# First stage of a decoder layer: another order of chunks, sums, scaling and loads

**Profiler page.** One profiled execution on the slowest core, in us unless ns is written; L12 is line 12 of the kernel. 1 busy time (PEld: TensorE's weight loads), 2 busy tenths in 40 slices (PEclk: granted clock), 3 DMA queues, 4 the chain that ended last, 5 costly groups with the idle time before them and its releaser, 6 DMA issues.

```text
span 669.2 us, 11143 instructions; the slowest of 8 cores (661.3 to 669.2 us)
## 1 busy us (share of the span) xinstructions
PE 615.1 (92%) x4378; PEld 565.6 (85%) x4378; DVE 296.1 (44%) x652; ACT 235.0 (35%) x515; POOL 235.9 (35%) x228
## 2 busy tenths in 40 slices
PE   0378999999997998999999999899999999999995
PEld 0368898788897987888999988789999999999993
DVE  5887411555455316677761111235443324333333
ACT  3334203433332315566551111113244124444443
POOL 2753432422036055766754210041200131445442
PEclk9989999999998998999999999999999999999998
DMA  8255116311001013012002033497769999998000
GB/s 245 91 142 207 32 65 208 138 34 45 18 1 64 1 67 127 32 33 65 32 1 64 6 120 126 103 291 239 224 201 317 334 329 340 335 323 315 1 1 31
DMA packets 25731, 89.50 MB, mean 134 GB/s; under 512 B 2968, under 2 KB 3992, under 8 KB 25680
## 3 DMA queue, kind: packets, MB, share of 16 engines
q1 hardware_dynamic: 25680, 88.80, 41.0%
HBM read 88.24 MB, written 0.54 MB: 133 GB/s over the span
## 4 chain that ended last, share of the span: by engine, by line
PE 81%; DVE 10%; ACT 3%; DMA 2%; issue 2%; POOL 1%; SPq 0%; DVEq 0%; ACTq 0%; POOLq 0%
PE ps L1470 26%; PE ps L393 16%; PE ps L395 16%; PE ps L394 16%; DVE xr L1363 4%; DMA da_lg<-in_flip 1%; PE ps L1558 1%; PE ps L1568 1%; PE ps L1704 1%; DMA xr<-in_x 1%; DVE W L1110 1%; DVE sb_e L1294 1%; POOL W L731 1%; DVE hT L1370 1%; PE ps L1714 1%
## 5 line engine op out<-in xcount | busy, mean ns | idle before, releaser
L393 PE MATMUL ps<-W,hT 128*128 128x256 f32 x384 | 113.4, 295 | 23.0 <-DVE hT L1370 23.0
L394 PE MATMUL ps<-W,hT 128*128 128x256 f32 x384 | 110.5, 288 | 0.0
L395 PE MATMUL ps<-W,hT 128*128 128x256 f32 x384 | 110.4, 288 | 0.0
L393 PEld LDWEIGHTS ps<-W,hT 128*128 128x128 f32 x384 | 75.1, 196 | 25.2 <-issue 24.8
L393 PE MATMUL ps<-hT,W 128*128 128x512 f32 x192 | 77.6, 404 | 0.0
L395 PE MATMUL ps<-hT,W 128*128 128x512 f32 x192 | 76.6, 399 | 0.0
L394 PE MATMUL ps<-hT,W 128*128 128x512 f32 x192 | 76.5, 398 | 0.0
L394 PEld LDWEIGHTS ps<-W,hT 128*128 128x128 f32 x384 | 74.9, 195 | 0.4 <-issue 0.2
L395 PEld LDWEIGHTS ps<-W,hT 128*128 128x128 f32 x384 | 74.7, 195 | 0.0
L721 POOL TENSOR_SCALAR W<-raw 128x1024 fp32r<-128x1024 f32 x22 | 23.8, 1082 | 122.7 <-PE ps L395 103.3
L1470 PEld LDWEIGHTS ps<-h_own,raw 128*128 128x128 f32 x480 | 56.3, 191 | 3.3 <-issue 2.7
(11 more groups left out here) (303 smaller groups left out, 1330.3 us busy)
## 6 DMA issues: line engine op xcount, KB each, us to landing
raw<-in_weights SPq DMA_DIRECT2D x82, 512.0 KB, 8.7
raw_w<-in_weights SPq DMA_DIRECT2D x35, 512.0 KB, 10.4
raw_k<-in_weights SPq DMA_DIRECT2D x23, 512.0 KB, 13.0
xr<-in_x SPq DMA_DIRECT2D x8, 512.0 KB, 6.0
raw_a<-in_weights SPq DMA_DIRECT2D x8, 512.0 KB, 13.4
da_bias<-bias_rows SPq DMA_DIRECT2D x4, 448.0 KB, 8.9
raw_v<-in_weights SPq DMA_DIRECT2D x2, 512.0 KB, 13.6
sb_mask_raw<-in_sb_masks SPq DMA_DIRECT2D x1, 580.0 KB, 5.8
```

Of the source, the lines that this page charges most:

```text
L393: eng.matmul(out, a_hi, b_hi, start=start, stop=False, skip_group_check=True)
L394: eng.matmul(out, a_hi, b_lo, start=False, stop=False, skip_group_check=True)
L395: return eng.matmul(out, a_lo, b_hi, start=False, stop=stop, skip_group_check=True)
```

**Timings so far.**

| what | value |
|---|---|
| median of 3 runs | 672.69 us (671.07 to 672.74) |
| the profiled execution's own time | 671.15 us |
| its span, on the slowest core (core 1) | 669.2 us |
| spans of the eight cores | 661.3 to 669.2 us |
| PE (TensorE matmul) busy | 615.1 us, 92% |
| DVE (VectorE) busy | 296.1 us, 44% |
| ACT (ScalarE) busy | 235.0 us, 35% |
| POOL (GpSimd) busy | 235.9 us, 35% |
| of the chain that ended last | PE 81%, DVE 10%, ACT 3%, DMA 2% |
| VectorE's scaling by the norm, 64 instructions (L1363) | 34.6 us, 611 ns each |

**Reference program.**

```python
def _rmsnorm(x, w):
    xf = x.astype(jnp.float32)
    y = xf * lax.rsqrt(jnp.mean(xf * xf, axis=-1, keepdims=True) + RMS_EPS)
    return (y * w.astype(jnp.float32)).astype(x.dtype)
...
    h = _rmsnorm(x, attn_norm_w[l])              # x: (1, 1024, 1024)
    (hq, hf, hi, hg, sq, sk, sv, dq, dk, dv, gate_logits) = _split_cols(h @ w_in[l])
    y_a = hgrn2_mixer(hq, hf, hi, hg, lb_all[l], hgrn_onorm_w[l]).astype(x.dtype) @ w_hgrn_out[l]
    ...
    x = x + ((g_a * y_a + g_b * y_b + g_c * y_c) @ w_out[l]).astype(x.dtype)
    x = x + conv_glu_ffn(_rmsnorm(x, ffn_norm_w[l]), w_up[l], conv_w[l], conv_b[l], w_down[l]).astype(x.dtype)
    return _rmsnorm(x, final_norm_w)
```

**Change tried.**

- Products: both halves of the value columns are computed for each chunk, in chunk order, instead of the second half lagging.
- Order: chunk 0 goes through squares, sum, root, the splits of weight units 0 and 1, and norm, before the squares of chunk 1. A new step `add` is apart from `sq`; `root` and `norm` of chunk q + 2 stand between the two halves of chunk q.
- Sums: eight blocks of squares are added pairwise to two, by VectorE for chunks 0 to 2 and by GpSimd from chunk 3 on (before: VectorE by one reduction for chunks 0 and 1, GpSimd by three additions for the others). TensorE adds the last two blocks by two matmuls into the same bank.
- Scaling: instead of eight instructions on 128 columns each, VectorE multiplies 1024 columns by the norm weight in the step `add`, and 1024 columns by the reciprocal root in the step `root`.
- The high part of the fourth weight unit is made by GpSimd instead of ScalarE. The step `rows` stands at chunk 6.
- Loads: chunk 0, the small constants, weight units 0 and 1, chunk 1, units 2 and 3, chunks 2 to 4; the identity matrix comes last.

```diff
     for q in range(CHUNKS):
-        add("V", (HG, 0, q), ("in", W_IN["hv"]))
-        if q % 2:
-            add("V", (HG, 1, q // 2), ("in", W_IN["hv"] + 2))
-    for q in range(CHUNKS // 2, NT):
-        add("V", (HG, 1, q), ("in", W_IN["hv"] + 2))
+        for half in range(2):
+            add("V", (HG, half, q), ("in", W_IN["hv"] + 2 * half))
...
-    order.extend([("sq", 0), ("sum", 0), ("sq", 1), ("root", 0), ("sum", 1)] + first_splits[:4])
-    order.extend([("sq", 2), ("root", 1), ("norm", 0)])
+    order.extend([("sq", 0), ("add", 0), ("hi", 0), ("hi", 1), ("sum", 0), ("root", 0), ("lo", 0), ("lo", 1), ("norm", 0),
+                  ("sq", 1), ("add", 1), ("hi", 2), ("lo", 2), ("hi", 3)])
...
+        if q == 0:
+            run(halves[0], [(2, ("sum", 1))])
+            order.extend([("root", 1), ("sq", 2), ("lo", 3), ("norm", 1), ("add", 2), ("sq", 3), ("add", 3), ("own",)])
+            run(halves[1])
+            continue
         if q + 3 < CHUNKS:
-            order.append(("sq", q + 3))
+            order.extend([("sq", q + 3), ("add", q + 3)])
+        first = [(1, ("sum", 2)), (2, ("root", 2)), (2, ("norm", 2)), (6, ("sum", 3))] if q == 1 else []
+        run(halves[0], first or [(1, ("sum", q + 2))] * (q + 2 < CHUNKS) + [(4, ("rows",))] * (q == ROWS_AT))
         if q + 2 < CHUNKS:
-            order.append(("root", q + 2))
+            order.extend([("root", q + 2), ("norm", q + 2)])
+        run(halves[1])
...
             load_x(0)
-            for dst, src in ((ident[:], dram["ident"]), (small[:, 0:2 * KT + 6], dram["small"])):
-                sp.dma_start(dst, src).then_inc(s["const_in"], 16)
-            load_x(1)
+            sp.dma_start(small[:, 0:2 * KT + 6], dram["small"]).then_inc(s["const_in"], 16)
             load_unit(0)
             load_unit(1)
-            load_x(2)
-            load_x(3)
+            load_x(1)
             load_unit(2)
             load_unit(3)
-            for q in range(4, X_SLOTS):
+            for q in range(2, X_SLOTS):
                 load_x(q)
...
-                    dve.tensor_reduce(sq_sum[:, q % 2], sq[:, q % 2].rearrange("p k t -> p t k"), AX.X,
-                                      ALU.add).then_inc(s["sq_sum_ok"], 1)
+                    if q < SUMS_DVE:
+                        dve.tensor_tensor(squares[:, 0:4], squares[:, 0:4], squares[:, 4:8], ALU.add).then_inc(s["sq_half_dve"], 1)
+                        dve.wait_ge(s["sq_half_dve"], q + 1)
+                        dve.tensor_tensor(squares[:, 0:PARTIAL], squares[:, 0:PARTIAL], squares[:, PARTIAL:2 * PARTIAL],
+                                          ALU.add).then_inc(s["sq_sum_ok"], 1)
...
+                    dve.tensor_tensor(x_q[:], x_q[:], small[:, 0:KT].rearrange("p (k o) -> p k o", o=1).to_broadcast([P, KT, CHUNK]),
+                                      ALU.mult).then_inc(s["xw_ok"], 1)
...
-                    for kt in range(KT):
-                        y = dve.scalar_tensor_tensor(out=xr[q % X_SLOTS][:, kt], in0=xr[q % X_SLOTS][:, kt], scalar=normw[:, 0, kt:kt + 1],
-                                                     in1=rstd[:, q % 2], op0=ALU.mult, op1=ALU.mult)
-                    y.then_inc(s["y_ok"], 1)
+                    dve.tensor_tensor(x_q[:], x_q[:], rstd[:, q % 2:q % 2 + 1].to_broadcast([P, KT, CHUNK]),
+                                      ALU.mult).then_inc(s["y_ok"], 1)
...
-                    pe.matmul(bank(4 + q % 2)[:, 0:CHUNK], ones[:], sq_sum[:, q % 2], start=True, stop=True).then_inc(s["ss_ok"], 1)
+                    for i in range(PARTIAL):
+                        mm = pe.matmul(bank(4 + q % 2)[:, 0:CHUNK], ones[:], sq[:, q % 2, i], start=i == 0, stop=i == PARTIAL - 1)
+                    mm.then_inc(s["ss_ok"], 1)
```

More of the change, by code:

```diff
@@ L57 @@
 NORM_DVE = 4
-SUMS_DVE = 2
+SUMS_DVE = 3
+PARTIAL = 2
+ROWS_AT = 6
 PAST = S - P
@@ L197, in hi_by @@
 def hi_by(i):
-    return "act" if i >= LATE or i in (2, 3) else "pool"
+    return "act" if i >= LATE or i == 2 else "pool"
 def lo_by(i):
@@ L252, in run @@
         order.extend(step for _, step in between)
-    first_splits = [(part, n) for n in range(SLOTS) for part in ("hi", "lo")]
     state["split"] = SLOTS
-    order.extend([("sq", 0), ("sum", 0), ("sq", 1), ("root", 0), ("sum", 1)] + first_splits[:4])
-    order.extend([("sq", 2), ("root", 1), ("norm", 0)])
+    order.extend([("sq", 0), ("add", 0), ("hi", 0), ("hi", 1), ("sum", 0), ("root", 0), ("lo", 0), ("lo", 1), ("norm", 0),
+                  ("sq", 1), ("add", 1), ("hi", 2), ("lo", 2), ("hi", 3)])
     leaving = []
     for q in range(CHUNKS):
+        halves = [parts_of(("V", (HG, half, q))) for half in range(2)]
+        order.extend(leaving)
+        leaving = [step for steps in halves[0] + halves[1] for step in steps if step[0] == "evac"]
+        halves = [[[step for step in steps if step[0] != "evac"] for steps in parts] for parts in halves]
+        if q == 0:
[3 more added lines that the diff above has]
+            continue
         if q + 3 < CHUNKS:
-            order.append(("sq", q + 3))
+            order.extend([("sq", q + 3), ("add", q + 3)])
+        first = [(1, ("sum", 2)), (2, ("root", 2)), (2, ("norm", 2)), (6, ("sum", 3))] if q == 1 else []
+        run(halves[0], first or [(1, ("sum", q + 2))] * (q + 2 < CHUNKS) + [(4, ("rows",))] * (q == ROWS_AT))
         if q + 2 < CHUNKS:
-            order.append(("root", q + 2))
[L264 to L275, removed]
+            order.extend([("root", q + 2), ("norm", q + 2)])
+        run(halves[1])
     order.extend(leaving)
-    run(parts_of(*[("V", (HG, 1, i)) for i in range(CHUNKS // 2, NT)]), [(3, ("rows",))])
     order.append(("wait_start",))
@@ L415 @@
 const_in rows_in sb_const_in done evacuated hi_act hi_pool lo_dve lo_pool
-sq_ok sq_half sq_sum_ok ss_ok ln_ok rstd_ok y_ok hT_hi hT_lo_dve hT_lo_pool ones_ok own_ok own_in head_in0 head_in1 halo_in levels_in x_own_in final_in
+sq_ok sq_half_dve sq_half_pool sq_sum_ok xw_ok ss_ok ln_ok rstd_ok y_ok hT_hi hT_lo_dve hT_lo_pool ones_ok own_ok own_in head_in0 head_in1 halo_in levels_in x_own_in final_in
 v_hi vrow_ok q_hi zeroed
@@ L476, in program @@
             sq = sb(start, "sq", [P, 2, KT, CHUNK])
-            sq_sum = sb(start, "sq_sum", [P, 2, CHUNK])
             rstd = sb(start, "rstd", [P, 2, CHUNK])
@@ L653, in _ @@
             load_x(0)
-            for dst, src in ((ident[:], dram["ident"]), (small[:, 0:2 * KT + 6], dram["small"])):
-                sp.dma_start(dst, src).then_inc(s["const_in"], 16)
-            load_x(1)
+            sp.dma_start(small[:, 0:2 * KT + 6], dram["small"]).then_inc(s["const_in"], 16)
             load_unit(0)
             load_unit(1)
-            load_x(2)
-            load_x(3)
+            load_x(1)
             load_unit(2)
             load_unit(3)
-            for q in range(4, X_SLOTS):
+            for q in range(2, X_SLOTS):
                 load_x(q)
-            for dst, src in ((hot[:], dram["hot"]), (rowmask[:], dram["row_mask"]), (lam4[:], dram["lam"])):
+            for dst, src in ((hot[:], dram["hot"]), (rowmask[:], dram["row_mask"]), (lam4[:], dram["lam"]),
+                             (ident[:], dram["ident"])):
                 sp.dma_start(dst, src).then_inc(s["rows_in"], 16)
@@ L745, in _ @@
                     split_lo(args[0])
-                elif kind == "sq" and args[0] >= SUMS_DVE:
+                elif kind == "add" and args[0] >= SUMS_DVE:
                     q = args[0]
                     pool.wait_ge(s["sq_ok"], q + 1)
[L750 to L755, removed]
+                    squares = sq[:, q % 2]
+                    pool.tensor_tensor(squares[:, 0:4], squares[:, 0:4], squares[:, 4:8], ALU.add).then_inc(s["sq_half_pool"], 1)
+                    pool.wait_ge(s["sq_half_pool"], q - SUMS_DVE + 1)
                     pool.wait_ge(s["sq_sum_ok"], q)
-                    pool.tensor_tensor(sq_sum[:, q % 2], squares[:, 0], squares[:, 1], ALU.add).then_inc(s["sq_sum_ok"], 1)
+                    pool.tensor_tensor(squares[:, 0:PARTIAL], squares[:, 0:PARTIAL], squares[:, PARTIAL:2 * PARTIAL],
+                                       ALU.add).then_inc(s["sq_sum_ok"], 1)
                 elif kind == "norm":
@@ L986, in _ @@
                     act.wait_ge(x_in[q % X_SLOTS], 16 * (q // X_SLOTS + 1))
-                    at_least(act, s["sq_sum_ok"], q - 1)
+                    at_least(act, s["ss_ok"], q - 1)
                     act.activation(sq[:, q % 2], xr[q % X_SLOTS][:], ACT.Square).then_inc(s["sq_ok"], 1)
@@ L994, in _ @@
                     act.wait_ge(s["ss_ok"], q + 1)
-                    act.wait_ge(s["const_in"], 32)
+                    act.wait_ge(s["const_in"], 16)
                     at_least(act, s["y_ok"], q - 1)
@@ L1334, in _ @@
                     up(args[0])
-                elif kind == "sq" and args[0] < SUMS_DVE:
+                elif kind == "add":
                     q = args[0]
                     dve.wait_ge(s["sq_ok"], q + 1)
```

(31 more changed lines are left out.)

**After the run.** Change in run time: -1.1%.

| | before | changed |
|---|---|---|
| median | 672.53 us (671.07 to 672.74, 4 runs) | 669.14 us (659.84 to 669.76, 4 runs) |
| profiled execution, its own time | 671.15 us | 669.43 us |
| span of its slowest core | 669.2 us (core 1) | 667.5 us (core 2) |
| measured again | median 671.71 us (669.23 to 673.99, 11 runs) | 660.85, 661.48 and 661.55 us, the three executions with a granted clock of 0.98 to 0.99 on all cores |

The ratio is 0.9888 with a 95% interval of 0.9839 to 0.9936, and 0.9842 (0.9814 to 0.9870) when measured again. In three of the four executions behind the first median cores 2 and 3 had a mean granted clock of 0.946 to 0.949 (in the profiled one it stood at 0.81 on them from about 45 to 206 us) and the kernel took 668.9 to 669.8 us, while the fourth took 659.84 us; the first ratio mixes the two kinds, the second holds undisturbed executions alone.

The account below looks back on a forecast made before the run. VectorE was taken to bound the first stage, which would end near 69 us instead of 91.4 us, 22 us less; with 1 us given back for weight splits, 672.7 - 21 = 651.7 us, range 645 to 660.

Parts of the forecast that it names:

- the promised 22: First stage, value columns of the input projection: predicted to end near 69 us instead of 91.4 us, 22 us less.
- That VectorE bounds the stage, not TensorE: Value-column stage: sixteen products need 46 us but take from 24.75 to 91.42 us, TensorE waiting 23.0 us for normalised chunks.
- The start ten us earlier, at 14.5 us: Start of the stage: with chunk 0 alone ahead and earlier weight loads, the first product starts at about 14.5 us.
- "Fifteen products from there, 43 us, plus 2 us for the bias rows and some 4 us of contention": Rest of the stage after chunk 0's second half waits until about 20 us: these terms end it near 69 us.
- That waits mostly vanish since root and norm run a chunk ahead: Later chunks of the stage: each gives TensorE two products, 5.75 us, so its waits for normalised chunks mostly vanish.
- That the 1024-column scaling speeds up the pace: VectorE's scaling per chunk: two 1024-column multiplies cost about 2.4 us alone instead of 5.00 us, one ahead of the root.
- That the work behind shifts along, with 1 us given back: Behind the stage: work waits for TensorE's products and moves earlier with them, less 1 us for later-freed weight-split slots.
- The way to the other side: Scaling beside GpSimd: each 1024-column multiply costs 5.00 us, a chunk 12 us of VectorE, kernel 685 us; slower had chance 0.03.

**Why the prediction was wrong in size.**

**The main cause.** The first stage, the value columns of the first mixer, ends about 13 us earlier (78.3 instead of 91.3 us on core 1), because its first product starts 8.5 us earlier (16.22 instead of 24.75 us) and TensorE waits 4.6 instead of 11.2 us behind it, less 2.1 us for the second matmul that the sum of each chunk now takes. After that the work shifts along, and where all cores kept a granted clock of 0.98 or more the kernel took 661 instead of 672 us, ratio 0.9842 (0.9814 to 0.9870). The forecast was 651.7 us: on core 1 some 9 us of the promised 22 are missing in the stage, and some 3 us more behind it. With the old sequence of products put back alone the stage ended at 84.2 us and the kernel gained 5.0 us; with the pairs of products (both halves of the columns at each chunk) as the only change it ended at 87.7 us and gained 1.3 us. Together the parts bring more than their sum, 13 us of the stage against 7 and 4: the early start alone left TensorE waiting 8.2 us behind its first product, and the pairs alone waited 5.5 us for the fourth weight unit.

**That VectorE bounds the stage, not TensorE.** Only half right, and here the sum began to go wrong. The prediction set the whole difference between 46 us of undisturbed products and the 66.7 us that the stage took down to VectorE's pace. The row of waits that it quoted, 23.0 us with 11.8 us ahead of the first product, left only 11.2 us to win. Of the rest, 5.8 us were matmuls that ran slower than undisturbed ones, most of them at half clock: the same 384 took 51.8 us on core 1, not 46 us, before and after. Another 3.5 us were sums and bias rows.

**The start ten us earlier, at 14.5 us.** Right in mechanism, 8.5 us in size (16.22 us): chunk 0 no longer stands behind the squares and the scaling of chunk 1.

**"Fifteen products from there, 43 us, plus 2 us for the bias rows and some 4 us of contention": the step that failed.** The prediction let the second product of chunk 0 wait for weight units until 20 us and counted the rest at the best spacing, 20 + 43 + 2 + 4 = 69 us. On core 1 these terms measured:

| term, us | predicted | measured |
|---|---|---|
| second product of chunk 0 starts | 20 | 22.55 |
| fifteen products | 43 | 46.5 |
| bias rows | 2 | 2.2 |
| waits (predicted as contention) | 4 | 4.4 |
| sums across partitions | not counted | 2.6 |
| end of the stage | 69 | 78.3 |

So of the 9.3 us that are missing 3.5 are slower products, 2.6 the sums, put at nothing without a reason, and 2.6 the later start of the second product. The 4 us for contention came out in size by luck: 4.1 us of the waits stand ahead of chunk 2, and more by order than by contention, since VectorE scales it only after the weight multiplications of chunks 3 and 4 and GpSimd makes its low part after copies and additions. Missed was what a wait can leave behind. After this one the granted clock is 0.50 for 6.8 us (1.2 instead of 2.4 GHz), and 22 matmuls take 0.21 us or more instead of 0.12 us from start to start: 2.3 of the 3.5 us by which the fifteen products exceed 43 us. The second product started at 22.55 us because the first, behind the idle stretch at the start, ran at 0.21 us a matmul as well; with the clock kept up it started no earlier than 22.09 us, after a wait of 1.7 us for a weight unit, so the 20 us were too early by either limit. The trace of before had shown the half clock too (core 1; stretch in us, its length, then busy us and count of PE, PEld, DVE, ACT and POOL, granted clock, DMA share, GB/s):

```profile
35.00:45.00 10.00, 7.51 (x51) 7.33 (x50) 7.89 (x16) 3.58 (x8) 4.15 (x5) 0.83 0.24 81
45.00:55.00 10.00, 7.59 (x52) 7.42 (x51) 8.22 (x14) 4.22 (x8) 7.02 (x7) 0.83 1.02 284
```

With TensorE kept busy in the two gaps by matmuls that nobody reads, the clock stayed at 1.00, the 384 matmuls took 47.5 instead of 51.9 us and the stage ended 2.3 us earlier although chunk 2 started no sooner; so the half clock is shown as the cause, not the operands. The Trainium skill, page "TensorE: Matmul & The Clock Gate", section "Part 1: The HAM clock gate", describes an idle array at 1.2 GHz and a busy one at 2.4 GHz; the trace agrees, with 0.22 us from start to start at 17 us, behind an idle stretch, and 0.12 us at 32 us.

**That waits mostly vanish since root and norm run a chunk ahead.** Right for chunks 3 to 7, wrong for chunk 2, and there is little room left behind it. With chunk 2 moved ahead on VectorE, and ScalarE instead of GpSimd copying the core's own rows, it started 3 us earlier, but the sum of chunk 5 then waited 3.5 us for GpSimd's additions (2.30 and 1.58 us), and the stage ended no earlier.

**That the 1024-column scaling speeds up the pace.** Wrong. With the eight small instructions put back alone the kernel took 678.5 us beside 678.7 us for the changed one on the same chip. The 5.00 us that the prediction took from before was one chunk beside a busy GpSimd; in the new order the eight took 3.2 us, and what they cost at the first product (1.5 us) was absorbed before chunk 2 started.

**That the work behind shifts along, with 1 us given back.** The place was named, the splits of weight units; the size was some 4 us on cores 1, 5 and 6 (core 1 takes 581.6 instead of 577.9 us behind the stage). The prediction blamed slots that come free later, but on core 1 the split waited for the landing of its unit. There the split of a weight unit on GpSimd (4.10 instead of 2.41 us) met VectorE's scans (2.56 instead of 0.39 us; the times are those of core 1), TensorE waited 2.3 us, and the clock was at half for 3.4 us; core 0 lost none of it and core 4 gained 6 us. The Trainium skill, page "SBUF — State Buffer", section "Who interferes with whom", says that a VectorE instruction with two inputs in SBUF and a GpSimd instruction that reads SBUF contend, and that the later one blocks wholly. The trace agrees: the split, which began 0.1 us behind a first scan, grew by 1.7 us, and the second scan, which began while the split ran, grew by 2.2 us and ended 0.3 us behind it.

**The way to the other side.** That each 1024-column multiplication would cost 5 us beside GpSimd, 12 us of VectorE a chunk and 685 us in all, did not come: they took 1.4 and 1.8 us on average.

**The measured median.** 669.14 us lies 8 us above these 661 us because in three of the four executions cores 2 and 3 had a mean granted clock of 0.946 to 0.949, in the profiled one by a level of 0.81 from about 45 to 206 us. That the prediction could not read from the trace of before, where no core showed it. Over two measurements it was seven of eleven executions of the changed kernel and none of fifteen of the kernel before; the cause stays open.

**What to carry to other kernels.**

A gap of TensorE can have two prices: the wait, and products at half clock behind it. Before a forecast counts products at their best spacing, it should look at the granted clock of the stretch and allow for half-clock products behind the gaps that remain; not each gap brings them (on core 1 before, two of five). What can be won from a pace is read from the row of waits behind the first product, here 11.2 us, and from the half clock that they bring, not from the time of the stage less the ideal, 20.5 us. And several engines in one loop take over from each other as the limit: the new start alone paid 5.0 us and the pairs of products alone 1.3 us, while the scaling that had cost 34.6 us of VectorE could be put back as it was without loss.

**What was not expected of the hardware.**

- The granted clock showed a level between the two: 0.81, on cores 2 and 3 alone, from about 45 to 206 us, while cores 0 and 1 beside them stood at 0.99 and 0.98 over the whole span. The Trainium skill, page "TensorE: Matmul & The Clock Gate", section "Seeing it yourself", tells of a limit of 13/16 (0.81) that takes a whole die once three of its cores run dense matmuls; the level agrees, the extent does not, since all eight cores ran dense products here and two slowed. In one stretch of core 2 it reads (length, busy us and count of PE, PEld, DVE, ACT and POOL, granted clock, DMA share, GB/s):

```profile
50.00:60.00 10.00, 10.00 (x77) 10.00 (x76) 6.72 (x9) 4.78 (x11) 7.51 (x4) 0.81 0.36 116
```

- Waits of nearly the same length did not do the same to the clock. In the changed kernel it stood at 0.50 for 3.4 us behind a wait of 2.27 us, at 114 us on core 1. With the eight small instructions put back, the same wait of 2.5 us ahead of chunk 2 was followed by 0.50 for 3.4 us on six cores and by 1.00 on two. And in the kernel before, on core 1, a wait of 3.4 us (until 32.9 us) left it at 1.00, while waits of 2.5 and 2.4 us (until 41.6 and 48.8 us) were followed by 0.50.
